# Layer 0: normed tiles written back during attention, and four more expert blocks in their place

**Profiler page.** The page is one execution under the profiler, slowest core; times in us unless marked ns, Lnnn a source line. Parts: engine busy times, 40 slices in busy tenths (PEclk is TensorE's granted clock), DMA queues, the critical chain, the costliest instruction groups (busy, mean ns, idle before and its releaser), DMA issues.

```text
span 1892.0 us, 26580 instructions; the slowest of 8 cores (1865.7 to 1892.0 us)
## 1 busy us (share of the span) xinstructions
PE 1313.7 (69%) x9705; PEld 798.5 (42%) x9847; DVE 1226.5 (65%) x2718; ACT 656.3 (35%) x1287; POOL 456.9 (24%) x579
## 2 busy tenths in 40 slices
PE   1578887778546566467167998898988095578776
PEld 1344444444334444345123544443444074456632
DVE  3356676767767566374267777777776676558658
ACT  1335554444322122122042544444443142223345
POOL 2131110100134344243201110101011154445322
PEclk9879998889768778688678999999999598789988
DMA  9989998754869999999997999999977969999988
GB/s 161 189 151 166 103 131 111 108 82 56 102 131 239 244 230 240 226 216 242 215 201 127 157 167 155 169 157 168 151 121 124 263 169 277 287 280 259 263 294 287
DMA packets 112587, 350.96 MB, mean 185 GB/s; under 512 B 31013, under 2 KB 31013, under 8 KB 107957
## 3 DMA queue, kind: packets, MB, share of 16 engines
q0 software_dynamic: 72160, 194.72, 64.3%
q1 hardware_dynamic: 40282, 154.36, 25.8%
HBM read 442.92 MB, written 154.15 MB: 316 GB/s over the span
## 4 chain that ended last, share of the span: by engine, by line
DMA 32%; DVE 29%; PE 29%; issue 5%; ACT 2%; POOL 1%; another core or an unknown queue 1%; DVEq 0%; SPq 0%; POOLq 0%; ACTq 0%
DMA sb_W<-moe_w 17%; PE bank L963 6%; PE bank L703 4%; DMA ys<-sb_hT,sb_slots 4%; PE bank L1066 3%; DMA sb_W<-attn_w_qkvP 2%; PE bank L1018 2%; DMA sb_fmb<-post_ln_bT 2%; PE bank L1029 2%; PE bank L977 2%; DMA sb_x<-gmlp_w_inP 2%; PE bank L800 2%; DVE sb_hT L1905 2%; PE bank L945 1%; DVE sb_cact_rep L1857 1%
## 5 line engine op out<-in xcount | busy, mean ns | idle before, releaser
L963 PE MATMUL bank<-sb_hT,sb_W 128*128 128x256 bf16 x1984 | 273.8, 298 | 176.2 <-DMA sb_W<-moe_w 176.2
L963 PEld LDWEIGHTS bank<-sb_hT,sb_W 128*128 128x128 bf16 x1984 | 206.5, 107 | 216.6 <-issue 179.7
L1759 DVE TENSOR_SCALAR sb_hT<-bank,sb_H 128x256 bf16<-128x256 f32 x256 | 126.4, 534 | 193.3 <-PE bank L945 192.1
L1263 ACT ACTIVATE sb_hT<-bank,sb_H 128x256 bf16<-128x256 f32 x256 | 130.4, 562 | 206.7 <-PE bank L945 206.7
L1273 ACT ACTIVATE sb_R<-bank 128x512 f32<-128x512 f32 x64 | 38.2, 597 | 287.3 <-PE bank L963 286.3
L1066 PE MATMUL bank<-sb_W,sb_Z 128*128 128x512 bf16 x495 | 129.2, 406 | 1.4 <-issue 0.7
L1029 PE MATMUL bank<-sb_x,sb_Z 128*128 128x512 bf16 x508 | 122.3, 383 | 9.9 <-DMA sb_x<-gmlp_w_inP 9.6
L1018 PE MATMUL bank<-sb_x,sb_Z 128*128 128x512 bf16 x488 | 123.0, 392 | 8.2 <-DVE sb_cact_rep L1857 4.4
L1967 POOL TENSOR_TENSOR sb_rstdt<-sb_mvt,sb_eps_t 128x1 f32<-128x1 f32 x48 | 9.0, 187 | 491.9 <-DVE sb_mvt L1490 491.9
L2069 POOL DMA_INDIRECT sb_hT<-xh,sb_slots x64 | 67.3, 1052 | 201.7 <-PE bank L945 129.8
L703 PE MATMUL bank<-sb_W,sb_hT 128*128 128x512 bf16 x369 | 112.7, 460 | 3.0 <-issue 2.5
(11 more groups left out here) (286 smaller groups left out, 2793.2 us busy)
## 6 DMA issues: line engine op xcount, KB each, us to landing
wb<-moe_w POOLq DMA_DIRECT2D x34, 1536.0 KB, 25.0
sb_W<-wb SPq DMA_DIRECT2D x32, 1536.0 KB, 14.4
sb_W<-moe_w POOLq DMA_DIRECT2D x30, 1536.0 KB, 27.0
sb_W<-ys SPq DMA_DIRECT2D x64, 512.0 KB, 11.0
sb_A<-adaP POOLq DMA_DIRECT2D x30, 512.0 KB, 16.1
sb_x<-xin SPq DMA_DIRECT2D x16, 512.0 KB, 10.6
xd<-sb_x SPq DMA_DIRECT2D x16, 512.0 KB, 12.7
sb_x<-gmlp_w_inP POOLq DMA_DIRECT2D x8, 1024.0 KB, 35.9
```

The costliest lines, as they stand in the source:

```text
L963: ins = pe(pe.queue.matmul(banks[b][:, f * 256:(f + 1) * 256], wgu[:, k, fc:fc + 128], hTe[i][:, k, :], start=(k == 0), stop=(k == 7)))
L1263: ins = act(act.queue.activation(out=hTe[e % 2][:, k, :], in_=banks[0][:, k2 * 256:(k2 + 1) * 256], func=AF.Identity, scale=H1[haff][:, k: ...
L1759: ins = dve(dve.queue.tensor_scalar(out=hTe[e % 2][:, k, :], in0=banks[1][:, k2 * 256:(k2 + 1) * 256], scalar1=H1[haff_i][:, k:k + 1], sca ...
```

**Starting point.**

- time, median of 3 runs: 1944.22 us (1942.12 to 1947.86)
- the profiled execution's own time: 1893.07 us
- its span, slowest core (core 2): 1892.0 us
- PE, DVE, ACT, POOL busy, share of the span: 69%, 65%, 35%, 24%
- bytes moved by DMA, one core: 350.96 MB
- chain that ended last: DMA, DVE, PE: 32%, 29%, 29%
- share of the chain: DMA sb_W<-moe_w: 17%
- first expert matmul of layer 0 (L963): at 549 us
- wait for the gating layer's w_in in the chain: from 913 us

**Computes.**

```python
for i in range(DEPTH):                       # DEPTH = 2, D_MODEL = 1024
    sh_m, sc_m, gt_m, sh_f, sc_f, gt_f = split(silu(c) @ ada_w[i] + ada_b[i], 6)
    h = x * (1 + sc_m) + sh_m
    y = sliding_window_sink_attention(h, ...) if i == 0 else chunked_spatial_gating(h, ...)
    x = layer_norm(ALPHA * x + (1 + gt_m) * y, post_ln_g[i, 0], post_ln_b[i, 0])
    h = x * (1 + sc_f) + sh_f
    y = hierarchical_moe(h, ...)             # 32 experts of width 256, two of them for each token
    x = layer_norm(ALPHA * x + (1 + gt_f) * y, post_ln_g[i, 1], post_ln_b[i, 1])
```

**Modification.** Tiles 0 to 11 get the affine during attention, two a step at most, with the norm's rows held in a part of `hTf` that is free by then (the first four xhat tiles), and are stored to `xd` in the following step. Their space in x takes expert blocks 4 to 7, requested in attention steps 12, 13, 14 and 16. Experts 0 to 3 are then followed in their slots by 8 to 11, experts 4 to 7 by none, later f by f + 4. The set of cast blocks changes; it still has ten. Block 3 is requested after the first row gathers. The last routing groups of both layers are (12, 13) and (14, 15) in place of (12, 13, 14) and (15). In layer 1 the rows of the last norm are loaded and scaled later, and two clears come earlier. The path for overfull experts is adapted too and not shown.

```diff
@@ -23,13 +23,15 @@
 NE = 32
 LAST = NE - 1
 PAD = 65536.0
-GROUPS = [(0, 4), (4, 4), (8, 4), (12, 3), (15, 1)]
+GROUPS = [(0, 4), (4, 4), (8, 4), (12, 2), (14, 2)]
+NA = 12
+AFFINE_AT = {t: max(8 + t // 2, t + 3) for t in range(NA)}
 NG = len(GROUPS)
 GROUP_OF = [g for g, (t0, n) in enumerate(GROUPS) for _ in range(n)]
 GROUP_END = {t0 + n - 1: g for g, (t0, n) in enumerate(GROUPS)}
 EARLY = [(j, nb) for j in (1, 0, 2, 4, 3) for nb in range(4)]
 REST = [(l, j, nb) for l, j in ((0, 5), (1, 1), (1, 0), (1, 4), (1, 3), (1, 2), (1, 5)) for nb in range(4)]
-CAST = [[ex for ex in range(4, NE) if ex % 3 == 2] + [31], [ex for ex in range(NE) if ex % 4 != 3]]
+CAST = [[ex for ex in range(8, NE) if ex % 5 in (0, 2)] + [31], [ex for ex in range(NE) if ex % 4 != 3]]
 MOD_ROW = {(0, 5): 3, (1, 2): 0, (1, 5): 1}
...
@@ -359,7 +361,17 @@
         def x_of(l, t):
             return xr[t % NX] if l else x[:, t, :]
+        A1e = hTf[:, 0:2048].bitcast(F32)
+        A0e = hTf[:, 2048:4096].bitcast(F32)
+
+        def refill(l, f):
+            if l == 0 and 0 <= f < 8:
+                return f + 8 if f < 4 else None
+            return f + 4 if 2 * l <= f < 28 else None
+
         def wslot(l, ex):
+            if l == 0 and 4 <= ex < 8:
+                return ex, xw[:, (ex - 4) * 6144:(ex - 3) * 6144]
             if l == 1 and ex < 2:
                 return 4 + ex, xw[:, ex * 6144:(ex + 1) * 6144]
             s_ = (ex - 2 * l) % 4
...
@@ -404,6 +416,7 @@
         ld_mask = dsig("ld_mask")
         ld_x = dsig("ld_x", 8)
         ld_qkv, ld_wo = dsig("ld_qkv", 2), dsig("ld_wo", 2)
+        ld_extra = {4: ld_qkv, 5: ld_qkv, 6: ld_wo, 7: ld_wo}
         ld_wide, ld_rest = dsig("ld_wide", 8), dsig("ld_rest", 2)
         ld_fm = dsig("ld_fm")
         st_mod = dsig("st_mod", 3)
...
@@ -954,7 +967,7 @@
                     b = 2 + up
                     open_bank(b)
                     if up == 0:
-                        pe.wait_ge(*(ld_wb if e in CAST[l] else ld_w)[s].at(l, e))
+                        pe.wait_ge(*(ld_extra[e] if l == 0 and e in ld_extra else (ld_wb if e in CAST[l] else ld_w)[s]).at(l, e))
                     for f in range(2):
                         fc = up * 256 + f * 128
                         for k in range(8):
...
@@ -1494,10 +1507,10 @@
                 tell(dve(dve.queue.scalar_tensor_tensor(out=nmr_[p][:], in0=mvt[:, t, 0:1], scalar=-1.0, in1=rstdt[:, t:t + 1],
                                               op0=ALU.mult, op1=ALU.mult)), dve_nmr, l, t)
-            def affine(l, t, xa):
-                link(dve(dve.queue.scalar_tensor_tensor(out=xa, in0=xa, scalar=mvt[:, t, 0:1], in1=A1[:],
+            def affine(l, t, xa, a1=A1[:], a0=A0[:]):
+                link(dve(dve.queue.scalar_tensor_tensor(out=xa, in0=xa, scalar=mvt[:, t, 0:1], in1=a1,
                                               op0=ALU.subtract, op1=ALU.mult)))
-                tell(dve(dve.queue.scalar_tensor_tensor(out=xa, in0=xa, scalar=rstdt[:, t:t + 1], in1=A0[:],
+                tell(dve(dve.queue.scalar_tensor_tensor(out=xa, in0=xa, scalar=rstdt[:, t:t + 1], in1=a0,
                                               op0=ALU.mult, op1=ALU.add)), dve_affine, l, t)
             def aset(n, gated_row=None):
...
@@ -1746,6 +1759,14 @@
                         dve.wait_ge(*act_xhat.at(0, t - 3))
                     neg_mean(0, t - 1, (t - 1) % 2)
                 route(0, t - 2)
+                if t == 7:
+                    dve.wait_ge(*ld_a.at("early"))
+                    dve(dve.queue.tensor_scalar(out=A1e, in0=A1e, scalar1=ALPHA, scalar2=None, op0=ALU.mult))
+                    tell(dve(dve.queue.tensor_scalar(out=A0e, in0=A0e, scalar1=ALPHA, scalar2=None, op0=ALU.mult)), dve_gprep, "early")
+                for u in range(NA):
+                    if AFFINE_AT[u] == t:
+                        dve.wait_ge(*act_xhat.at(0, u))
+                        affine(0, u, x[:, u, :], A1e, A0e)
             aset(0)
             dve.settle()
             yield
...
@@ -1820,8 +1841,8 @@
                          dve_gprep, "Lc", h)
             def middle0(e):
-                if 0 <= e - 2 < NT:
-                    affine(0, e - 2, x[:, e - 2, :])
+                if NA <= e + NA - 2 < NT:
+                    affine(0, e + NA - 2, x[:, e + NA - 2, :])
             def hook0(e):
                 if e == NT + 4:
...
@@ -1913,11 +1934,11 @@
                     if cb == 2:
                         dve.wait_ge(*act_xhat.at("g", t + 2))
                         affine(1, t + 2, xr[(t + 2) % NX])
-                if i == 4 * NT + 4:
+                if i == 4 * NT - 3:
+                    dve.wait_ge(*dve_v.at("vln", NT - 1, 3))
                     dve(dve.queue.memset(hrow[0], 0.0))
                     dve(dve.queue.memset(hrow[1], 0.0))
-                if i == 4 * NT + 8:
-                    aset(2)
+            aset(2)
             dve.settle()
             yield
             yield from dense_dve(dve, 1)
...
@@ -2000,7 +2021,8 @@
             def load_expert(l, ex):
                 if ex not in CAST[l]:
                     s, v = wslot(l, ex)
-                    pool(pool.queue.dma_start(out=pieces(v, 3), in_=rows_of(wmoe_d[l, ex]))).then_inc(*ld_w[s].next(l, ex))
+                    event = ld_extra[ex] if l == 0 and ex in ld_extra else ld_w[s]
+                    pool(pool.queue.dma_start(out=pieces(v, 3), in_=rows_of(wmoe_d[l, ex]))).then_inc(*event.next(l, ex))
             last_row, last_result = pool.queue.to_reg(NT * 128 - 1), pool.queue.to_reg(2 * NT * 128 - 1)
             pool(pool.queue.dma_start(out=ident[:], in_=ident_d)).then_inc(*ld_ident.next())
...
@@ -2055,9 +2077,13 @@
                         rest(n + 2)
                 if 0 <= t - 1 < NT:
                     tile_rsqrt(0, t - 1)
+                if t in (12, 13, 14, 16):
+                    ex = min(t - 8, 7)
+                    for u in range(3 * (ex - 4), 3 * (ex - 3)):
+                        pool.wait_ge(*st_xd.at(0, u))
+                    load_expert(0, ex)
             pool.wait_ge(*pe_at.at("wo", NT - 1, 1))
             load_expert(0, 2)
-            load_expert(0, 3)
             pool.wait_ge(*dve_route.at(0, NG - 1, "flag"))
             pool.settle()
             yield
...
@@ -2087,6 +2113,8 @@
                 pool.wait_ge(*pe_route.at("lg", l, NT - 1))
                 for e in range(3):
                     fetch(e)
+                if l == 0:
+                    load_expert(0, 3)
                 pool.wait_ge(*dve_rows.at(l, "hrow"))
                 fetch(3)
                 pool.wait_ge(*pe_T.at(l, 0, 1, 1))
...
@@ -2095,14 +2123,16 @@
                     if e + 5 < NE:
                         pool.wait_ge(*pe_T.at(l, e + 1, 1, 1))
                         fetch(e + 5)
-                    if 2 * l <= e - 1 < 28 and e + 3 not in CAST[l]:
+                    n = refill(l, e - 1)
+                    if n is not None and n not in CAST[l]:
                         pool.wait_ge(*pe_dn.at(l, e - 1, 1, 1))
-                        load_expert(l, e + 3)
+                        load_expert(l, n)
                     if e >= 1:
                         give(e - 1)
                     hook(e)
             def load_win(c):
+                pool.wait_ge(*pe_dn.at(0, 7, 1, 1))
                 pool.wait_ge(*st_xd.at(0, 2 * c))
                 pool.wait_ge(*st_xd.at(0, 2 * c + 1))
                 turn = wide("win", c)
...
@@ -2247,13 +2277,22 @@
                     if t == 2:
                         store_xh(0, 0, hTf[:, 0:D])
                     store_xh(0, t - 1, hTf[:, (t - 1) * D:t * D])
-                if t == NT - 1:
-                    sp.wait_ge(*pe_ada.at("r", len(REST) - 1))
-                    load_aset(0)
+                if t == 6:
+                    for u in range(4):
+                        sp.wait_ge(*st_xh.at(0, u))
+                        sp.wait_ge(*pe_fin.at(0, u, 1))
+                    bc_load(A1e, lng_d[0:1, :], ld_a, "early", "g")
+                    bc_load(A0e, lnb_d[0:1, :], ld_a, "early")
+                for u in range(NA):
+                    if AFFINE_AT[u] == t - 1:
+                        sp.wait_ge(*dve_affine.at(0, u))
+                        store_xd(0, u)
                 if t == NT:
                     sp.wait_ge(*pe_at.at("wo", NT - 1, 1))
                     sp.wait_ge(*st_mod.at(3))
                     bc_load(gtbf[:], mod_d[3:4, :], ld_gt, "f", 0)
+                    sp.wait_ge(*pe_ada.at("r", len(REST) - 1))
+                    load_aset(0)
             sp.wait_ge(*dve_route.at(0, NG - 1, "flag"))
             sp.settle()
             yield
...
@@ -2263,14 +2302,14 @@
                 for e in range(NE + 1):
                     if e >= 1:
                         sp.wait_ge(*pe_dn.at(l, e - 1, 1, 1))
-                        if 2 * l <= e - 1 < 28:
-                            load_expert(l, e + 3)
+                        if refill(l, e - 1) is not None:
```

(30 more changed lines are left out.)

**Predicted.** The prediction took the DMA engines to bound the first mixture of experts. Its terms summed as 1944 - 49 + 18 - 8 = 1905 us; it predicted 1903 us, range 1873 to 1935.

**Effect.** New time over old: 1.0078, so slower.

The change made the kernel slower. Its median over 33 runs is 1913.71 us (1903.46 to 1968.24), against 1901.88 us (1887.31 to 1953.84) of the kernel before in 33 runs, the three given ahead among them; the ratio is 1.0078, with a 95% interval of 1.0054 to 1.0101. That is about 15 us. All ratios leave out the executions in which the cores of one die show a lower granted clock and the time is longer, so this one is not the 1.0062 of the two medians. The profiled execution's slowest core has a span of 1909.1 us, against 1892.0 us.

What follows compares the result with a forecast made beforehand.

Steps and rivals of the forecast that it cites:

- The bound of the expert stage: First mixture of experts, about 549 to 913 us: DMA engines bound it; 59 us of their time leave it.
- What of this becomes time: Expert stage: of 59 us DMA time leaving, 10 us taken back for a thin queue, 49 us gained.
- The gap that the forecast named: Expert stage: no block is requested as experts 4 to 7 finish, so the queue runs thin afterwards; 10 us lost.
- Attention, the step that failed: Attention: grows by 18 us, from norms in steps with routing plus scaling and shared DMA.
- The forecast's 15 us for them: Attention steps 9, 10, 13 and 14: they carry routing and six of the norms, some 15 us.
- a half-free stretch from 400 to 500 us: Last attention tiles: DMA engines only half busy, and most of the new requests fall where half is free.
- Routing in pairs: Both ends of routing: smaller last groups take out ranking of three tiles, estimated 6 us each, part real: 8 us.
- The strongest way to the other side: Attention: delayed adaptive weights and small loads, three more 20 us waits plus norms, ending near 1960 us; slower had chance 0.11.

**Why the prediction was wrong.**

The prediction was 1903 us from 1944, a gain of 2% (its terms sum to 1905; the other 2 us have no source). Measured was a ratio of 1.0078, a loss of about 15 us. That the median after, 1913.71 us, lies near 1903 is luck: the base of 1944 us came from three runs, and the median of the 33 that include them is 1901.88 us. The main cause: the work was moved in front of the expert stage into attention, and attention was not slack. The expert stage became 31.7 us shorter, but attention became 41.1 us longer and the way from it to the first expert 15.2, so that the stage's first matmul came 51 us later (547.3 to 598.4 us, mean of the cores). With the four early weight blocks left out and everything else of the change kept, the kernel was still 0.9% slower than before (1.0049 to 1.0131); with the norms' VectorE instructions left out instead, it was level with before (0.9999, 0.9953 to 1.0044).

The forecast summed to 39 us less; the stretches up to the end of the expert stage came to 19.6 us more. Of these 58.6 us, attention makes 23.1, the expert stage 17.3, the way to the first expert 15.2 and the end of routing 3.0.

The bound of the expert stage. It was said that the DMA engines bound it, and that 59 us of their time would leave it. That was right: they were busy for 347.1 us in it before and 291.8 us after, 55 us less.

What of this becomes time. The forecast took 49 of the 59 us, with 10 lost because nothing is requested as experts 4 to 7 finish. Measured were 31.7 us. The stage had 10 us of idle DMA time before and 34 after. The gap that the forecast named was there and of about its size: while experts 4 to 7 were worked the engines' busy share was 0.79 for 1.02, some 9 us. What it had not was a second one, of some 15 us, in the last quarter of the stage (0.75 and 0.83 for 1.00 and 0.95). A ring of eight slots filled the first, and the stage still took 326.2 us, with the share at 0.37 in its last eighth. There TensorE no longer waited for weight blocks, and the chain stopped on the scatters of results (up to 47 us). What would turn the rest into time stays open, and so does the part of the other choice of cast blocks, which no run separates.

Attention, the step that failed. The forecast put 18 us on it, by counting norm instructions in the steps with routing and a little for scaling and shared DMA. Measured were 41.1 us. By its parts:

- The norms. About 11 us: leaving their instructions out took 5.7, 3.1 and 1.9 us off the steps of tiles 8 to 9, 10 to 11 and 11 to 12, and nothing clear elsewhere. The forecast's 15 us for them was near.
- The row loads of the early norm. 12 us, not foreseen as a wait: two 0.5 MB broadcasts stood in SyncE's queue right ahead of the 4 KB load on which step 7 waits, which then landed in 30.9 us in place of 20.3 (mean of the cores). Issued behind it, the step was 31.6 us, for 43.1 after the change and 30.9 before it, but the interval from tile 7 to 8 became 3.8 us longer, as VectorE then waits there for the rows themselves.
- Tile 9 to 10, 6.5 us more, in which no norm counts (35.6 us without them). It waits for another 4 KB load, which was requested 1.4 us later after the statistics of tile 9, behind two tile stores, and landed in 23.1 us in place of 18.0. With the norm's row loads issued later, the same two stores stood ahead of it and it landed in 18.2 us. So the stores alone do not explain the longer landing, and its cause stays open.
- Tiles 12 to 15, 8.9 us more. On average TensorE waits there 4.6 us for adaptive weights, for 0 before and 0 without the early blocks. But without the blocks the three steps were no shorter, and with the old routing groups only 3.4 us of the last came back. This part stays unsettled.

The way to the first expert, not in the sum at all. It grew from 15.1 to 30.3 us, because the early blocks fill the DMA engines (0.99 busy in the last 85 us, 0.84 before) just when the last row stores and the first gathers must pass; without the early blocks it was 16.2 us. The forecast had read a half-free stretch from 400 to 500 us and given the new blocks to it, without asking what small transfer comes at its end. Moving one of the blocks behind the gathers did not help: the way stayed at 30.5 us. There the first expert was held by a wait of VectorE, 16.4 us on average (0.1 before), for the norm's rows of the last four tiles. The change requests these behind the last tile, at 550 us, where they had been requested at 497; an earlier request was not tried. So of the 18 us by which the early blocks shorten the expert stage, 14 are paid back before it begins.

Routing in pairs. The forecast was 8 us from both layers. The end of routing became 5.0 us shorter in layer 0 (28.4 to 23.4) and 8.1 in layer 1 (33.3 to 25.2), but the interval from tile 14 to 15 just ahead of it grew, in layer 0 by 2.7 us (3.4 of it come back with the old groups) and in layer 1 by 4.6. That leaves some 6 us.

The strongest way to the other side that the forecast named was three more waits of 20 us, as stores and early blocks delay the small loads and adaptive weights that attention waits on. A slower kernel was given a chance of 0.11. The 1960 us of this way are 16 above its base of 1944, and about 15 were measured, but that the sizes agree is luck, as the waits were others. Attention grew as much without the early blocks (406.9 us, with them 404.1). The one small load that was shown to be delayed by a request of the change stood behind row loads, and what the blocks did delay were the last row stores and the first gathers.

**What to carry to other kernels.**

Free DMA time is read where the waiting small transfers are, not as a mean over 100 us: before large loads are moved into a half-idle stretch, list what small load, store or gather at its end is on the chain, and in which queue it stands. Work taken out of a full stage comes back as time only until the next wait, and each us must be set against the stage that takes it in. A part that helps its own stage can be near neutral as a whole: here the blocks won 18 us and cost 14.

**What the runs showed of the hardware.**

A 4 KB load on SyncE's queue took 20.1 us to land in step 7 of the kernel before, and 32.3 us with two 0.5 MB loads ahead of it in that queue (20.3 and 30.9 us as means of the eight cores). The hardware queue used 3.2 us of all engines per MB (25.8% of 1892 us for 154.36 MB), so the two loads are an estimated 3.4 us of it, and the small load landed 10.6 us later. Row stores of 256 KB on SyncE's queue took up to 28.4 us to land beside four more 1.5 MB blocks on GpSimd's queue, up to 41.1 us with one of these blocks requested later and the next one earlier, and up to 16.2 us without the four.
